# A two-layer mixer trunk on one core: layers written out, transposes and row statistics a tile later, the first two tiles of a layer block by block

## Chip, cores and metric

One NeuronCore of a Trainium2 chip. The metric is the device time of one execution in microseconds. Before the change it is 1993.5 us, the median of three runs (1992.83 to 1997.98).

## What is computed

A decoder trunk of two layers on 512 tokens of 1024 channels, float32. Cut to what matters:

```python
for l in range(2):
    h = rms_norm(x, g_mix[l])
    z = h @ w_in[l]                               # 1024 x 10752
    qa, ka, va, ga, ub, vb, qc, kc, vc, gates = split_cols(z)
    ya = retention(rotary(qa), rotary(ka), va)    # 4 heads, chunks of 128
    ya = silu(ga) * rms_normalize(ya) * ret_norm_g[l]
    yb = spatial_gating(gelu(ub), gelu(vb), ...)  # 4 groups, chunks of 128
    qc, kc = rms_normalize(qc) * q_gain, rms_normalize(kc) * k_gain
    # 4 heads x 3 dilation groups; the groups' outputs are weighted by
    # their softmax denominators
    outs, lses = dilated_window_attention(qc, kc, vc, (128,1),(512,4),(2048,16))
    yc = sum(softmax(lses) * outs)
    gt = sigmoid(gates)
    merged = gt[0]*(ya @ w_branch[l,0]) + gt[1]*(yb @ w_branch[l,1]) + gt[2]*(yc @ w_branch[l,2])
    x = x + merged @ w_o[l]
    h = rms_norm(x, g_ffn[l])
    gate, up = split(h @ w_gate_up[l])            # 2 x 2816
    x = x + (silu(gate) * up) @ w_down[l]
```

## The kernel before

Everything is held transposed, channels on partitions and the 512 tokens along the free dimension. An output tile is 128 channels by 512 tokens, one PSUM bank; `TILES` lists the tiles of a layer in the order in which they are made, and `BLOCKS[i]` the 128x128 weight blocks of tile i (8 for most, 4 for a branch projection, 11 for a down projection). Float32 precision comes from three float32r matmuls for each block: the weight's high part by the input's high part, the weight's high part by the input's low part, and the weight's low part by the input's high part. The function `main(base, i, first, end)` of TensorE issues blocks first to end of tile i. Tiles use the two `main_bank`s in turn, so the first block of tile i waits for `tile_stored` of tile i-2, the eviction of that tile by VectorE.

Weights come in slabs of 8 blocks (512 KB). SP loads a slab into one of three `raw` buffers, ScalarE rounds it to `w_high` (L838), VectorE subtracts to get `w_low` (L1005). There are three slots for split slabs. A layer's first two slabs are split ahead of it; slab 2 is split in the steps behind tile 0 (`split_low` stands behind the eviction there).

`schedule()` writes one list of steps for a layer, `STEPS`, by hand: for each tile its `main`, then `pre[i]`, the eviction `evac`, the low parts of slabs, then `post[i]`. Each engine walks through the same list and does its share of each step, in order; semaphores with a number for each step tie the engines together. So the list sets the order of the work on each engine. TensorE, ScalarE and VectorE run the list inside a hardware loop over the two layers (`Fori`), with semaphore values relative to a register; SP has a loop of its own.

The steps that matter here, for an attention head h whose first tile is t (tiles t to t+2 are its keys, t+3 to t+5 its queries, t+6 to t+8 its values, and t+9 is the next head's first):

- `rowstat`, `rowstd`: sums of squares of the keys over a column of ones on TensorE, the root on ScalarE; `rowinv` is VectorE's reciprocal (L1160), `rowscale` its product.
- `scores` on TensorE at t+7 and t+8, `expo` on ScalarE and VectorE.
- `gather`, `swap`: row maxima and sums are written to DRAM and read back in the other order of tokens (by SP's queue, L598 to L608).
- `weigh` (in `pre[t+10]`; for the last head in `post[t+9]`): VectorE waits for the pairs (L1209), works out the weights of the groups and multiplies the probabilities (up to L1226).
- `ptrans` (L776), `pv`, `high yc`, `low yc`: TensorE transposes the probabilities, multiplies by the values, and the result is split into high and low parts.

A retention head has `rscore`, `rpv`, `ocopy`, `square`, `split_sq`, `rowstat r`, `rowstd r`, `rowinv r`, `rowscale r` and `high yr` in the same way.

At the start of a layer and of its feed-forward half the input h = x * gain is used unscaled, and 1/rms of each token (`norm_rstd`) is multiplied in at the eviction. Its chain is: squares on ScalarE, their sum (on GpSimd for the first norm, L544), `stat` on TensorE, `rstd` (root on ScalarE, reciprocal on VectorE, L1152), `bcast` on TensorE (L742), `keep_rstd` on VectorE (L1064), then the eviction of the first tile. Before the change `stat` stands behind six of the eight blocks of the first tile and `bcast` behind the last one.

Of the kernel before, what the change touches and what calls it, by code (L numbers as in the profile page):

```python
# [31 lines left out]
DEPTH = 2  # L32
EPS = 1e-6
HEADS = 4
N_GROUP = 3
D_FF = 2816
KT = D_MODEL // P
# [7 lines left out]
RAW_SLOTS = 3  # L45
# [38 lines left out]
TILES = tiles_of_layer()  # L84
# [15 lines left out]
STRIDE = 16 * SLABS  # L100
# [7 lines left out]
               for s in range(SLABS)]  # L108

SPLIT_AHEAD = 2  # L110


PROJECTION_EVENTS = []
# [43 lines left out]
def schedule():  # L157
    pre = {i: [] for i in range(len(TILES))}
    post = {i: [] for i in range(len(TILES))}
    for h in range(HEADS):  # L160
        t = AT["k", h, 0]
        for j in range(N_GROUP):

            post[t + j] += [("square", "ck", h, j), ("split_sq", "ck", h, j)]

            pre[t + (1, 4, 4)[j]] += [("rowstat", "ck", h, j), ("rowstd", "ck", h, j)]
            post[t + 3 + j] += [("rowinv", "ck", h, j), ("rowscale", "ck", h, j)]

            post[t + 3 + j] += [("square", "cq", h, j)]
            pre[t + 4 + j] += [("stat", "cq", h, j)]  # L170
            if j > 0:
                pre[t + 7 + j] += [("vtrans", "v", h, j)]
        pre[t + 6] += [("rstd", "cq", h)]
        pre[t + 7] += [("scores", h, 0), ("scores", h, 1), ("expo", h, 0), ("vtrans", "v", h, 0)]
        pre[t + 8] += [("scores", h, 2), ("scores", h, 3), ("expo", h, 1)]
        post[t + 8] += [("gather", h), ("swap", h)]
        if h < HEADS - 1:
            pre[t + 10] += [("weigh", h)]
        pre[t + 11] += [("ptrans", h, 0), ("ptrans", h, 1)]
        pre[t + 12] += [("ptrans", h, 2), ("pv", h, 0), ("ptrans", h, 3)]  # L180
        pre[t + 13] += [("pv", h, 1), ("pv", h, 2), ("high", "yc", h), ("low", "yc", h)]
    for h in range(HEADS):
        t = AT["rq", h]
        post[t] += [("rotate", "rq", h)]
        if h == 0:

            post[t] += [("weigh", HEADS - 1)]
        post[t + 1] += [("rotate", "rk", h)]
        pre[t + 3] += [("vtrans", "rv", h)] + [("rscore", h, m) for m in range(2)]
        pre[t + 4] += [("rscore", h, m) for m in range(2, BLK)]  # L190
        pre[t + 5] += [("rpv", h), ("ocopy", h), ("square", "r", h), ("split_sq", "r", h)]
        pre[t + 6] += [("rowstat", "r", h), ("rowstd", "r", h)]
        post[t + 6] += [("rowinv", "r", h)]
        post[t + 7 + (h == HEADS - 1)] += [("rowscale", "r", h), ("high", "yr", h), ("low", "yr", h)]
    t = AT["sv", 0]
    for c in range(HEADS):
        pre[t + c + 1] += [("vtrans", "sv", c)]
    post[t + 4] += [("lnvar",)]
    for b in range(BLK):
        post[t + 5 + b] += [("ln", b)]  # L200
    for g in range(HEADS):
        post[AT["gate", 0, 2 + 2 * g] if g < 3 else AT["gate", 1, 0]] += [("mix", g), ("high", "ys", g), ("low", "ys", g)]
    for n in range(KT):
        post[AT["proj", 1, n]] += [("high", "m", n), ("low", "m", n)]

        for tile, which in ((AT["wo", n], 1), (AT["down", 1, n], "next")):
            post[tile] += [("high", "h", which, n), ("low", "h", which, n), ("square", "n", which, n)]
            if n > 0:
                post[tile] += [("sumsq", "n", which, n)]
            if n == KT - 1:  # L210
                pre[tile] += [("load_sqrt",)]
    for half in range(2):
        for j in range(FF_HALF):
            post[AT["fup", half, j]] += [("high", "f", half, j), ("low", "f", half, j)]


    post[AT["down", 1, KT - 2]] += [("fill_split",), ("split_high", "next", 0), ("split_low", "next", 0)]
    pre[AT["down", 1, KT - 1]] += [("split_high", "next", 1), ("split_low", "next", 1)]

    pre[AT["down", 1, 0]] = [("fill_ahead",)] + pre[AT["down", 1, 0]]  # L220

    steps, split = [], SPLIT_AHEAD
    for i in range(len(TILES)):
        if i in AFTER_NORM:

            w = AFTER_NORM.index(i)
            steps += [("main", i, 0, NORM_AT), ("stat", "n", w), ("rstd", "n", w), ("main", i, NORM_AT, KT),
                      ("bcast", "n", w), ("keep_rstd", w)]
        else:
            steps.append(("main", i, 0, len(BLOCKS[i])))  # L230
        todo = []
        while split < PART_SLOTS or (split < SLABS and FIRST_USE[split - PART_SLOTS + 1] <= i + 1
                                     and LAST_BLOCK[SLOT_BEFORE[split]][0] <= i):
            todo.append(split)
            split += 1

        for s in todo:
            steps.append(("split_high", s))
            if FIRST_USE[s] <= i:
                steps.append(("split_low", s))  # L240
        steps += pre[i] + [("evac", i)] + [("split_low", s) for s in todo if FIRST_USE[s] > i] + post[i]
    assert split == SLABS
    return steps

NORM_AT = KT - 2
AFTER_NORM = (AT["k", 0, 0], AT["fgate", 0, 0])
STEPS = schedule()

# [45 lines left out]
def build(nc, x_in, weights, gain_first, vecs, spatial, rows, rotation, decay, masks, ident_in, pairs_dram, out):  # L296
    with ExitStack() as ctx:  # L297
# [99 lines left out]
        tile_stored = signal("tile_stored", keys("evac"))  # L397
# [48 lines left out]
        out_stored = ctx.enter_context(nc.semaphore("out_stored"))  # L446
        x_loaded = [ctx.enter_context(nc.semaphore(f"x_loaded{n}")) for n in range(KT)]

        def layer_base(eng, layer):


            base = eng.snap(layer * STRIDE)
            eng.get_value_cache().nocache = True
            return base

        def by_phase(dst, src, other, permuted):

            if not permuted:
# [97 lines left out]
        def _(sp):  # L556
            def load(base, s, row_of):
                slot = s % RAW_SLOTS
                sp.dma_start(raw[:, slot, :, :].rearrange("p a n -> p (a n)"),
                             weights[bass.ds(row_of, 1)].rearrange("a p n -> (a p) n")).then_inc(  # L560
                    raw_loaded[slot].sem, 16)
# [50 lines left out]
                                                    for h in range(1, HEADS)}  # L612

            sp.dma_start(first_gain[:, :], gain_first).then_inc(first_gain_loaded, 16)
            for n in range(KT):
                sp.dma_start(xT[:, n, :], x_in[:, n, :]).then_inc(x_loaded[n], 16)
                if n == 1:
                    load(0, 0, 0)
            sp.dma_start(ident[:, :], ident_in).then_inc(ident_loaded, 16)
            for s in range(1, RAW_SLOTS):  # L620
                load(0, s, s)
            sp.dma_start(mask_bits[:, :, :], masks).then_inc(tables_loaded, 16)
            sp.dma_start(rot[:, :, :], rotation).then_inc(tables_loaded, 16)
            load_spatial(0)
            with sp.Fori(0, DEPTH) as layer:
                base = layer_base(sp, layer)

                sp.wait_ge(low_ready.sem, low_ready.at(base, "h", 0, KT - 1))
                load_vecs(layer)
                for s in range(RAW_SLOTS, SLABS + RAW_SLOTS):  # L630
# [37 lines left out]
        def _(pe):  # L668
# [5 lines left out]
            seen_inputs = set()  # L674

            def main(base, i, first, end):

                if i >= 2 and first == 0:
                    pe.wait_ge(tile_stored.sem, tile_stored.at(base, i - 2))
                o, blocks = main_bank[i % 2], BLOCKS[i]  # L680
                for n in range(first, end):
                    s, place, k = blocks[n]
# [41 lines left out]
                    pe.wait_ge(score_taken.sem, score_taken.at(base, *S_USERS[n - 2]))  # L724
                return score_bank[n % 2]

            with pe.Fori(0, DEPTH * STRIDE, STRIDE) as base:
                pe.get_value_cache().nocache = True
                for kind, *key in STEPS:
                    key = tuple(key)  # L730
                    if kind == "main":
# [29 lines left out]
                    elif kind == "scores":  # L761
                        h, u = key
# [63 lines left out]
        def _(act):  # L826
# [20 lines left out]
            act.activation(sqrt_out[:, :], eps[:, :], ACT.Sqrt)  # L847

            act.wait_ge(first_gain_loaded, 16)
            for n in range(KT):  # L850
                act.wait_ge(x_loaded[n], 16)
                high_of_x(h_high[:, n, :], n, first_gain)
                if n >= 2:
                    act.wait_ge(summed.sem, summed.at(0, "n", 0, max(n - 2, 1)))
                act.activation(sq[:, n % 2, :], xT[:, n, :], ACT.Square).then_inc(squared.sem, 1)
                if n == 1:
                    split(0, 0)
            for s in range(1, SPLIT_AHEAD):
                split(0, s)
            with act.Fori(0, DEPTH * STRIDE, STRIDE) as base:  # L860
                act.get_value_cache().nocache = True
                for kind, *key in STEPS:
                    key = tuple(key)
                    if kind == "split_high":
# [130 lines left out]
        def _(dve):  # L995
# [12 lines left out]
            def low_of_x(dst, high, n, gain):  # L1008

                dve.scalar_tensor_tensor(halves(dst), parted(xT[:, n, :]), gain[:, n:n + 1], halves(high), ALU.mult,  # L1010
                                         ALU.subtract).then_inc(low_ready.sem, 1)

            dve.wait_ge(first_gain_loaded, 16)
            for n in range(KT):
                dve.wait_ge(high_ready.sem, high_ready.at(0, "h", 0, n))
                low_of_x(h_low[:, n, :], h_high[:, n, :], n, first_gain)
                if n == 1:
                    split(0, 0)
            for s in range(1, SPLIT_AHEAD):
                split(0, s)  # L1020
            with dve.Fori(0, DEPTH * STRIDE, STRIDE) as base:
                dve.get_value_cache().nocache = True
                chained = [0]

                def chain(ins):
# [349 lines left out]
```

## Time and profile before

| what | value |
|---|---|
| median of three runs | 1993.5 us |
| the profiled execution | 1989.74 us |
| its span, first to last instruction | 1988.0 us |
| mean granted TensorE clock in it | 0.995 of full |
| TensorE busy | 1946.7 us, 98% |
| VectorE busy | 1137.6 us, 57% |
| ScalarE busy | 777.2 us, 39% |
| GpSimd busy | 11.0 us, 1% |
| DMA | 192.02 MB, mean 97 GB/s |

The busy table tells which engine the span belongs to. A busy TensorE is an engine with matmuls under way; its lost time shows in the table of waits, as the idle time in front of an instruction and what ended it, and in the starts of the matmuls in the timeline, which are 0.2155 us apart for 512 columns at the full clock. The chain that ended last covers only the last two microseconds here, so it says nothing of the middle. Records with "PE" are matmuls, with "DVE" VectorE, "ACT" ScalarE, "POOL" GpSimd.

### The profile page before, as it was taken

The numbers are of one execution on the slowest core, as the hardware profiler recorded it, in microseconds if no ns is written. First come the engines' busy times: TensorE is split into PE (matmuls) and PEld (weight loads), VectorE is DVE, ScalarE is ACT, GpSimd is POOL, SyncE is SP. The second block draws the span as 40 slices with busy tenths as digits, with TensorE's granted clock in tenths as the row PEclk, the third lists the DMA queues.
The fourth block names the chain that finished last, engine by engine and source line by source line (L and its number), as shares of the span: only waits on it lengthen the run. The fifth ranks groups of instructions, "written<-read, shape, count | busy, mean of one in ns | idle before, by whom it ended". The sixth has DMA issues, their size and how long they took to land. (4 is left out here: it accounts for less than half of the span.)

```text
span 1988.0 us, 27744 instructions
## 1 busy us (share of the span) xinstructions
PE 1946.7 (98%) x9368; PEld 1698.1 (85%) x9368; DVE 1137.6 (57%) x1516; ACT 777.2 (39%) x1090; POOL 11.0 (1%) x11
## 2 busy tenths in 40 slices
PE   7999999999999999999999999999999999999999
PEld 6888888888888888888878888888888888888888
DVE  6666667645656554345465566576465665534455
ACT  4444443434334432233335444444333444322334
POOL 2000000000000000000000000000000000000000
PEclk9999999999999999999999999999999999999999
DMA  5222222233332332323322222222333332333333
GB/s 184 77 80 74 75 75 95 81 106 96 96 127 96 96 106 87 115 97 106 96 93 85 65 75 85 65 96 91 97 100 101 118 105 93 100 99 103 106 97 127
DMA packets 65474, 192.02 MB, mean 97 GB/s; under 512 B 17200, under 2 KB 17456, under 8 KB 65328
## 3 DMA queue, kind: packets, MB, share of 16 engines
q1 hardware_dynamic: 65328, 190.17, 30.0%
q8 instruction: 80, 1.31, 0.3%
q14 instruction: 66, 0.54, 0.1%
HBM read 187.98 MB, written 2.16 MB: 96 GB/s over the span
## 5 line engine op out<-in xcount | busy, mean ns | idle before, releaser
L672 PE MATMUL bank<-h_high,w_high 128*128 128x512 f32 x2048 | 791.0, 386 | 15.1 <-DVE w_low L1005 11.0
L672 PE MATMUL bank<-h_low,w_high 128*128 128x512 f32 x2048 | 780.3, 381 | 0.0
L672 PE MATMUL bank<-h_high,w_low 128*128 128x512 f32 x2048 | 779.6, 381 | 0.0
L838 ACT ACTIVATE w_high<-raw 128x1024 fp32r<-128x1024 f32 x342 | 360.9, 1056 | 928.8 <-PE bank L672 927.0
L1005 DVE TENSOR_TENSOR w_low<-raw,w_high 128x1024 fp32r<-128x1024 f32 x342 | 417.8, 1225 | 66.0 <-ACT w_high L838 49.4
L672 PEld LDWEIGHTS bank<-h_high,w_high 128*128 128x128 f32 x2048 | 389.8, 190 | 71.3 <-issue 16.7
L672 PEld LDWEIGHTS bank<-h_high,w_low 128*128 128x128 f32 x2048 | 389.6, 190 | 56.0
L672 PEld LDWEIGHTS bank<-h_low,w_high 128*128 128x128 f32 x2048 | 389.6, 190 | 54.4
L672 PE MATMUL bank<-in_high,w_high 128*128 128x512 f32 x672 | 255.3, 380 | 0.4 <-DVE in_low L1139 0.4
L672 PE MATMUL bank<-in_low,w_high 128*128 128x512 f32 x672 | 254.7, 379 | 0.0
L672 PE MATMUL bank<-in_high,w_low 128*128 128x512 f32 x672 | 254.7, 379 | 0.0
L1088 DVE TENSOR_TENSOR scaled<-bank,norm_rstd 128x512 f32<-128x512 f32 x164 | 119.2, 727 | 166.3 <-PE bank L672 165.2
L672 PEld LDWEIGHTS bank<-in_high,w_high 128*128 128x128 f32 x672 | 127.0, 189 | 19.7 <-DVE in_low L1139 1.2
L672 PEld LDWEIGHTS bank<-in_high,w_low 128*128 128x128 f32 x672 | 127.0, 189 | 18.0
L672 PEld LDWEIGHTS bank<-in_low,w_high 128*128 128x128 f32 x672 | 127.0, 189 | 17.9
L1110 DVE TENSOR_TENSOR xT<-bank,xT 128x512 f32<-128x512 f32 x48 | 33.2, 692 | 147.4 <-PE bank L672 147.4
L1117 DVE TENSOR_TENSOR tmp<-bank,norm_rstd 128x512 f32<-128x512 f32 x44 | 30.4, 692 | 137.6 <-PE bank L672 137.6
L951 ACT ACTIVATE in_high<-prod 128x512 fp32r<-128x512 f32 x76 | 67.8, 893 | 89.9 <-DVEq L1107 33.6
L672 PE MATMUL bank<-work 128*128 128x128 f32 (+2 forms) x496 | 78.0, 305 | 0.0
L1139 DVE TENSOR_TENSOR in_low<-prod,in_high 128x512 fp32r<-128x512 f32 x76 | 63.0, 829 | 23.3 <-ACT in_high L951 23.3
L672 PEld LDWEIGHTS bank<-work 128*128 128x128 f32 x496 | 65.7, 191 | 6.2 <-issue 3.8
L897 ACT ACTIVATE work<-scaled 128x512 f32<-128x512 f32 x108 | 66.7, 617 | 5.3 <-DVE scaled L1088 5.1
(108 smaller groups left out, 1086.3 us busy)
## 6 DMA issues: line engine op xcount, KB each, us to landing
raw<-weights SPq DMA_DIRECT2D x343, 512.0 KB, 3.4
row<-rows SPq DMA_DIRECT2D x3, 768.0 KB, 4.7
xT<-x_t SPq DMA_DIRECT2D x8, 256.0 KB, 6.7
decay_sb<-decay SPq DMA_DIRECT2D x8, 256.0 KB, 3.9
out_t<-xT SPq DMA_DIRECT2D x8, 256.0 KB, 5.6
sgw<-spatial SPq DMA_DIRECT2D x3, 256.0 KB, 2.7
rot<-rotation SPq DMA_DIRECT2D x1, 512.0 KB, 8.7
pairs_by_token<-pairs SPq DMA_DIRECT2D x16, 4.0 KB, 4.9
```

Of the source, the lines that this page charges most:

```text
L672: return pe.matmul(o, w, m, start=start, stop=stop)
L838: act.activation(w_high[:, PART_SLOT[s], :, :], raw[:, s % RAW_SLOTS, :, :], ACT.Copy).then_inc(part_high_w.sem, 1)
L897: act.activation(dst, src, func).then_inc(activated.sem, 1)
L951: act.activation(halves(parts(key)[0]), parted(src), ACT.Copy).then_inc(high_ready.sem, 1)
L1005: dve.tensor_tensor(w_low[:, PART_SLOT[s], :, :], raw[:, s % RAW_SLOTS, :, :], w_high[:, PART_SLOT[s], :, :], ALU.subtract).then_inc(part_ ...
L1088: dve.tensor_tensor(*operands, ALU.mult).then_inc(tile_stored.sem, 1)
L1110: dve.tensor_tensor(xT[:, t[-1], :], src, xT[:, t[-1], :], ALU.add).then_inc(tile_stored.sem, 1)
L1117: chain(dve.tensor_tensor(tmp[:, :], src, norm_rstd[:, :], ALU.mult))
L1139: dve.tensor_tensor(halves(lo), parted(src), halves(hi), ALU.subtract).then_inc(low_ready.sem, 1)
```

## The change

Four edits. The loops over layers of all engines are written out in Python. `ptrans`, `pv` and the split of `yc` stand one tile later, as do the first row statistic of a head's keys and the retention steps from `rpv` on. At the start of a layer the blocks of its first two tiles alternate, and `stat`, `rstd` and `bcast` follow behind all sixteen; at the feed-forward half the second tile's blocks are put between these steps. At the kernel's start SP loads slab 0 ahead of x and slab 1 behind the first block of x, and the splits follow that order. `weigh` and the eviction order are not touched.

```diff
-            pre[t + (1, 4, 4)[j]] += [("rowstat", "ck", h, j), ("rowstd", "ck", h, j)]
+            pre[t + (2, 4, 4)[j]] += [("rowstat", "ck", h, j), ("rowstd", "ck", h, j)]
...
             pre[t + 10] += [("weigh", h)]
-        pre[t + 11] += [("ptrans", h, 0), ("ptrans", h, 1)]
-        pre[t + 12] += [("ptrans", h, 2), ("pv", h, 0), ("ptrans", h, 3)]
-        pre[t + 13] += [("pv", h, 1), ("pv", h, 2), ("high", "yc", h), ("low", "yc", h)]
+        pre[t + 12] += [("ptrans", h, 0), ("ptrans", h, 1)]
+        pre[t + 13] += [("ptrans", h, 2), ("pv", h, 0), ("ptrans", h, 3)]
+        pre[t + 14] += [("pv", h, 1), ("pv", h, 2), ("high", "yc", h), ("low", "yc", h)]
...
-        pre[t + 5] += [("rpv", h), ("ocopy", h), ("square", "r", h), ("split_sq", "r", h)]
-        pre[t + 6] += [("rowstat", "r", h), ("rowstd", "r", h)]
-        post[t + 6] += [("rowinv", "r", h)]
-        post[t + 7 + (h == HEADS - 1)] += [("rowscale", "r", h), ("high", "yr", h), ("low", "yr", h)]
+        pre[t + 6] += [("rpv", h), ("ocopy", h), ("square", "r", h), ("split_sq", "r", h)]
+        pre[t + 7] += [("rowstat", "r", h), ("rowstd", "r", h)]
+        post[t + 7] += [("rowinv", "r", h)]
+        post[t + 8] += [("rowscale", "r", h), ("high", "yr", h), ("low", "yr", h)]
...
             w = AFTER_NORM.index(i)
-            steps += [("main", i, 0, NORM_AT), ("stat", "n", w), ("rstd", "n", w), ("main", i, NORM_AT, KT),
-                      ("bcast", "n", w), ("keep_rstd", w)]
-        else:
+            if w == 0:
+                steps += [("main", j, k, k + 1) for k in range(KT) for j in (i, i + 1)]
+                steps += [("stat", "n", w), ("rstd", "n", w), ("bcast", "n", w), ("keep_rstd", w)]
+            else:
+                steps += [("main", i, 0, KT), ("main", i + 1, 0, STAT_AT), ("stat", "n", w), ("rstd", "n", w),
+                          ("main", i + 1, STAT_AT, BCAST_AT), ("bcast", "n", w), ("keep_rstd", w),
+                          ("main", i + 1, BCAST_AT, KT)]
+        elif i - 1 not in AFTER_NORM:
             steps.append(("main", i, 0, len(BLOCKS[i])))
...
-NORM_AT = KT - 2
+STAT_AT, BCAST_AT = 3, KT - 1
...
             sp.dma_start(first_gain[:, :], gain_first).then_inc(first_gain_loaded, 16)
+            load(0, 0, 0)
             for n in range(KT):
                 sp.dma_start(xT[:, n, :], x_in[:, n, :]).then_inc(x_loaded[n], 16)
-                if n == 1:
-                    load(0, 0, 0)
+                if n == SECOND_SLAB_AT:
+                    load(0, 1, 1)
             sp.dma_start(ident[:, :], ident_in).then_inc(ident_loaded, 16)
-            for s in range(1, RAW_SLOTS):
+            for s in range(SPLIT_AHEAD, RAW_SLOTS):
                 load(0, s, s)
...
                 if i >= 2 and first == 0:
                     pe.wait_ge(tile_stored.sem, tile_stored.at(base, i - 2))
+                elif base > 0 and first == 0:
+                    pe.wait_ge(tile_stored.sem, tile_stored.at(base - STRIDE, len(TILES) - 2 + i))
...
-            with pe.Fori(0, DEPTH * STRIDE, STRIDE) as base:
-                pe.get_value_cache().nocache = True
+            for base in range(0, DEPTH * STRIDE, STRIDE):
+                seen_inputs.clear()
...
             act.wait_ge(first_gain_loaded, 16)
+            split(0, 0)
             for n in range(KT):
...
-                if n == 1:
-                    split(0, 0)
-            for s in range(1, SPLIT_AHEAD):
-                split(0, s)
-            with act.Fori(0, DEPTH * STRIDE, STRIDE) as base:
-                act.get_value_cache().nocache = True
+                if n == SECOND_SLAB_AT:
+                    split(0, 1)
+            for base in range(0, DEPTH * STRIDE, STRIDE):
```

`SECOND_SLAB_AT` is 0. VectorE's start and loop are changed as ScalarE's, SP's loop over layers in the same way.

## Rows read from the trace of the kernel before

**Rows 1.** The page's first part, busy us, share of the span, instructions.

```profile
PE 1946.7 (98%) x9368; PEld 1698.1 (85%) x9368; DVE 1137.6 (57%) x1516; ACT 777.2 (39%) x1090; POOL 11.0 (1%) x11
```

**Rows 2.** TensorE's waits: line, waited for: us in total, times, longest.

```profile
PE bank L776 <- DVE work L1226: 17.1, 8, 4.0
PE bank L672 <- DVE w_low L1005: 11.0, 1, 11.0
...
PE bank L672 <- DVE work L544: 2.1, 2, 1.1
```

**Rows 3.** Timeline of VectorE, first head: start us, us, instruction, idle before, releaser.

```profile
90.85 0.17 DVE L1209 TENSOR_TENSOR shift<-pairs 128x8 f32<-128x8 f32 x1 [5.47 <-DMA pairs<-pairs_by_token]
...
93.50 1.29 DVE L1226 TENSOR_TENSOR work<-work,factor 128x512 f32<-128x512 f32 x2
94.71 1.06 DVE L1091 TENSOR_TENSOR work<-bank,norm_rstd 128x512 f32<-128x512 f32 x1
```

**Rows 4.** Timeline of TensorE, first head.

```profile
92.47 0.38 PE L672 MATMUL bank<-h_low,w_high 128*128 128x512 f32 x1
92.69 0.38 PE L672 MATMUL bank<-h_high,w_low 128*128 128x512 f32 x1
94.92 0.98 PE L776 MATMUL bank<-identity,work 128*128 128x128 f32 x7 [1.86 <-DVE work L1226]
95.90 0.48 PE L672 MATMUL bank<-h_high,w_high 128*128 128x512 f32 x1
```

**Rows 5.** Timeline of all engines, last head of the second layer.

```profile
1269.20 0.68 DVE L1088 TENSOR_TENSOR scaled<-bank,norm_rstd 128x512 f32<-128x512 f32 x1
...
1270.71 0.77 PE L672 MATMUL bank<-h_high,w_high 128*128 128x512 f32 x1
```

**Rows 6.** Timeline of TensorE, transposes that wait for nothing.

```profile
101.18 0.60 PE L776 MATMUL bank<-identity,work 128*128 128x128 f32 x4
101.62 1.73 PE L672 MATMUL bank<-work 128*128 128x128 f32 x14
```

**Rows 7.** Busy us (instructions) by stretch; PEclk is the granted clock.

```profile
95.00:100.00 5.00, 5.00 (x26) 4.28 (x27) 4.67 (x6) 4.05 (x7) 0.00 (x0) 1.00 0.35 103
...
220.50:225.50 5.00, 5.00 (x18) 4.00 (x19) 4.67 (x6) 4.03 (x7) 0.00 (x0) 0.66 0.34 108
...
1269.50:1274.50 5.00, 5.00 (x19) 4.34 (x20) 4.94 (x8) 1.09 (x2) 0.00 (x0) 0.66 0.29 105
```

**Rows 8.** Timeline of TensorE at the turn of the layer loop.

```profile
997.90 0.38 PE L672 MATMUL bank<-in_high,w_low 128*128 128x512 f32 x1
1002.43 0.48 PE L672 MATMUL bank<-h_high,w_high 128*128 128x512 f32 x1 [4.15 <-issue]
...
1008.10 0.95 PE L672 MATMUL bank<-ones,work 128*128 128x1 f32 x8
...
1010.29 0.60 PE L742 MATMUL bank<-identity,rs 128*128 128x128 f32 x4
1010.64 0.46 PE L672 MATMUL bank<-h_high,w_high 128*128 128x512 f32 x1
```

**Rows 9.** Timeline of VectorE behind the first statistic of the second layer.

```profile
1009.38 0.18 DVE L1152 RECIPROCAL rs<-std 128x4 f32<-128x4 f32 x1 [8.21 <-ACT std L937]
1010.92 0.69 DVE L1064 COPY norm_rstd<-bank 128x512 f32<-128x512 f32 x1 [1.36 <-PE bank L742]
...
1012.02 0.69 DVE L1091 TENSOR_TENSOR work<-bank,norm_rstd 128x512 f32<-128x512 f32 x1
1012.63 2.35 DVE L1005 TENSOR_TENSOR w_low<-raw,w_high 128x1024 fp32r<-128x1024 f32 x2
```

**Rows 10.** Timeline of GpSimd at the start.

```profile
6.81 1.30 POOL L544 TENSOR_TENSOR work<-sq 128x512 f32<-128x512 f32 x1 [6.36 <-ACT sq L855]
10.81 10.24 POOL L544 TENSOR_TENSOR work<-work,sq 128x512 f32<-128x512 f32 x6 [2.69 <-ACT sq L855]
```

**Rows 11.** Timeline of TensorE at the end of the first layer's tile 1.

```profile
31.72 0.38 PE L672 MATMUL bank<-h_high,w_low 128*128 128x512 f32 x1
```

More of the change, by code:

```diff
@@ L110 @@
 SPLIT_AHEAD = 2
+SECOND_SLAB_AT = 0
 PROJECTION_EVENTS = []
@@ L447, in build @@
         x_loaded = [ctx.enter_context(nc.semaphore(f"x_loaded{n}")) for n in range(KT)]
[L449 to L454, printed above, removed]
         def by_phase(dst, src, other, permuted):
@@ L624, in _ @@
             load_spatial(0)
-            with sp.Fori(0, DEPTH) as layer:
-                base = layer_base(sp, layer)
+            for layer in range(DEPTH):
+                base = layer * STRIDE
                 sp.wait_ge(low_ready.sem, low_ready.at(base, "h", 0, KT - 1))
@@ L1011, in low_of_x @@
                                          ALU.subtract).then_inc(low_ready.sem, 1)
+            split(0, 0)
             dve.wait_ge(first_gain_loaded, 16)
@@ L1016, in _ @@
                 low_of_x(h_low[:, n, :], h_high[:, n, :], n, first_gain)
[L1017 to L1022, printed above, removed]
+                if n == SECOND_SLAB_AT:
+                    split(0, 1)
+            for base in range(0, DEPTH * STRIDE, STRIDE):
                 chained = [0]
```

## The prediction

> **What bounds the kernel.** The page's busy table comes first: TensorE is busy for 98% of the span and its weight loads overlap it [rows 1], so the end moves when TensorE's queue gains or loses time, and with little else. VectorE (57%) and ScalarE (39%) matter only where TensorE waits for them. So the second view is that of TensorE's waits [rows 2]: 17.1 us in front of the attention transposes of L776 (8 times: four heads, two layers), 2 x 1.1 us for the sum of squares of the second norm (the 11.0 us before the first matmul is the load phase); at the turn of the layer loop 4.15 us more [rows 8]. Everything else is a dense row of matmuls 0.2155 us apart (one pair is 92.69 - 92.47 = 0.22 [rows 4]; 0.2155 is the mean over a tile's 24); where nothing is waited for, moving a step changes nothing. The third view is the timeline round each of these waits, and the fourth the granted clock behind them.
>
> **Part 1, the transposes a tile later, looked at as a queue.** Write t for the first tile of a head. Before: weigh(h) stands in VectorE's order ahead of the eviction of tile t+10. TensorE runs tile t+11, then the seven transposes ptrans 0 and 1 (they wait for weigh), then tile t+12, whose first matmul waits for tile_stored(t+10), as there are two main banks. The diff moves ptrans and pv, and leaves weigh and this second wait where they are. In the first head the pairs come back from DRAM at 90.85, the last multiply of weigh ends at 94.79, and the eviction of t+10 runs from 94.71 to 95.77 [rows 3]. TensorE has its last matmul at 92.69, the transposes at 94.92, and tile t+12 at 95.90 [rows 4]: that is 0.13 us after the eviction, not after the transposes. The transposes filled a gap that the eviction would have left anyway. With them gone from there, TensorE waits for the same 95.77 and starts t+12 at 95.90 again, and the seven transposes are now paid in a dense stretch. Four of them cost 101.62 - 101.18 = 0.44 us there, 0.11 each [rows 6], so seven cost 0.77 us; 8 x 0.77 = +6.2 us. What comes back: where the main matmul had waited for the transposes and not for the eviction, it now starts earlier. In the eighth head the eviction ends at 1269.88 and the matmul came at 1270.71 instead of about 1270.01 [rows 5], 0.7 us; the sixth head gives about 0.45 and the fourth 0.15 in the same way, the other five nothing. Net: +6.2 - 1.3 = **+4.9 us**, with ends +3 (the moved steps also fill small gaps) and +6.5.
>
> **The clock behind these gaps.** The idle stretch of TensorE gets longer, since transposes no longer break it: first head from 92.69 + 0.22 to 94.92 = 2.0 us before, to 95.90 = 3.0 us after [rows 4]. Over the eight heads (first and last in [rows 4, 5]) the stretches are 1.6 to 2.4 us before and one of 4.2, and 2.6 to 3.2 and one of 5.1 after. Behind three of the eight the granted clock fell: 0.66 in the five microseconds behind the third head, with 18 matmuls started where a fast stretch has 26, and the same behind the sixth and the eighth, the last of the three [rows 7]. That costs 8 x 0.2155 = 1.7 us each. So of the seven short stretches two fell, and the two longest that I can lay beside them, 4.2 us before the sixth head and 4.15 us at the loop's turn [rows 8], fell both (0.43 us from matmul to matmul behind the turn, 18 of them from 1002.43 to 1008.10 where a fast stretch takes 3.9 us). For stretches of 3 us I take 6 or 7 of eight. The run that was profiled is 1989.7 us where the median is 1993.5; as 1.7 us is the step, I take the median to have about two more such falls than the profile, five. The change then adds 1.5 x 1.7 = **+2.6 us**; bounds 0 (none more) and 5 x 1.7 = +8.5 (all eight against the profile's three). The Trainium skill, "TensorE: Matmul & The Clock Gate" (the section on why this matters for your kernels), says that idle gaps between bursts of matmuls send the clock to half, which speaks against this edit; by it alone every head would fall and the sum would be about 3 us higher. The trace agrees for the two longest gaps and not for five of the eight in front of L776.
>
> **Part 2, the layers written out.** At the turn TensorE's last matmul starts at 997.90 and the next at 1002.43, 4.15 us of it with nothing to wait for [rows 8]. This goes. But a new wait comes in its place, because both first tiles now end before the statistic, and no matmul is left to run while the norm's factor is worked out; tile 2 needs tile_stored(0), and slab 2's low part, which VectorE makes behind that eviction. Worked out: first matmul about 998.3; the first block of tile 1 waits for the last eviction of the old layer (new wait; it ends at 999.0, so 999.15); 45 matmuls x 0.2155 = 9.7, statistic at 1008.85. Behind it, by the distances of before [rows 8, 9]: statistic 1008.10, reciprocal 1009.38 + 0.18, broadcast 0.13 later, copy 0.63 behind the broadcast, eviction 1.10 behind the copy's start (1012.02 - 1010.92), 0.61 to the low parts, of which the first takes 1.2, 0.13 to TensorE: 1.46 + 0.13 + 0.63 + 1.10 + 0.61 + 1.2 + 0.13 = 5.3 us. Tile 2 starts at 1014.1. Before, tile 1 started at 1010.64 and took 24 x 0.2155, so tile 2 could start at 1015.8 (the row statistic between them is paid in both). Gain 1.7 us at the full clock. Yet the gap is 5.3 - 0.8 us with four short transposes in it, longer than those behind which the clock fell, and one fall costs 1.7. Together **0**, ends -1.7 and +0.5. The Trainium skill, "Runtime: NRT & Kernel Launch" (Instruction fetch mechanics), says that a taken branch out of the fetched pages stalls an engine until its target is fetched, where straight code is fetched ahead; the 4.15 us row agrees. By that rule alone the part would give -4.2 us. Within a layer, some 4,700 matmuls of straight code, the trace shows no such gap, so I take the longer program to cost nothing.
>
> **Part 3, the start.** Before, slab 0 lies behind two blocks of x; now slabs 0 and 1 lie ahead of the second. GpSimd's first add starts at 6.81, its other six take 10.24 us from 10.81, 1.71 each, and end at 21.05 [rows 10]; they hold the statistic. Between the two lies slab 0: its landing and its split on ScalarE. After, both slabs land before x1, and ScalarE makes both w_high before x1's square. So the first add comes where the second stood, and a little later, about 11.4 (slab 1 is half a megabyte more, less what x1 to x3 took), the second one add and one square behind it, 13.6, and the last ends at 23.9. TensorE meanwhile does 48 matmuls instead of 18, the first of them twice as far apart as the rest, like the 18 in five microseconds of [rows 7], and is through at about the same time or a little later: statistic at 24.6. Plus 5.3 = 29.9 for tile 2, and one fall of the clock, 1.7: 31.6. Before, tile 1's last matmul stood at 31.72, so it ended at 31.93 [rows 11]. **-0.3 us**, ends -2.5 and +2.5, as neither the landing times nor the clock in this order can be read from the trace.
>
> **Part 4, the rest.** At the second norm (two times) the wait of 1.1 us for the sum [rows 2] is filled with three blocks of the next tile. But only three matmuls (0.65 us) now follow the broadcast, while copy, eviction and hand-over take 2.4 us after its start: a new gap of about 1.3 us before the third tile. 0, ends -0.5 and +0.5 each. Row statistics a tile later (one of ck, all of r, with rpv, ocopy, the square and rowinv) showed no wait before and move into tiles where VectorE still has room: four tiles of a retention head hold some 21 us of its work for 24 us of TensorE. 0 to +1. SP's slab 3 is released by the last low part of h, about 2 us later than before at the start, and lands before it is split: 0.
>
> **Sum.** +4.9 + 2.6 + 0 - 0.3 + 0 = +7.2 us. The profiled execution has 1988.0 us span and 1989.7 in all; without the allowance of two falls for the median it would give 1988.0 + 4.9 + 3.5 x 1.7 - 0.3 = 1998.6 of span, some 2000.3 in all. On the median of 1993.5 the sum gives 2000.7. A measurement of this kernel can tell about 0.3%, 6 us, from no change, so the forecast lies just past that bound.
>
> **Rivals.** *Same:* the clock falls no more often than before, and both first-tile gaps keep it: 4.9 - 1.7 - 2 = +1.2, 1994.7. For it: five of the eight gaps of about 2 us kept the clock. Against it: the two long ones lost it. The rest of the likeliest case's low end lies here too. *Faster:* the wait does go, because the eviction of t+10 is not what holds tile t+12. Then 18.4 us of idle before L776 and three falls (4.3) go, and the turn's gap with its 1.7: about -24, 1969. It decides at one point: whether the eviction ends more than 0.1 us before weigh does. For it speaks only that the wait is booked on weigh in [rows 2]; against it that the eviction starts as weigh ends, and that t+12 starts 0.13 behind it [rows 3, 4]. *Slower still:* the clock falls in all eight heads and the start comes at its upper end: 4.9 + 3 x 1.7 + 2.5 = +12.5, 2006. *It doesn't do what it says:* the transposes do move; what doesn't go is the wait, and that is the forecast.
>
> **Chances.** Forecast (1997 to 2003) 0.52, same-case 0.28, faster 0.08, slower still 0.12. Of the forecast's 0.52, 0.12 lies within 0.3%. So faster 0.08, same 0.40, slower 0.52. The range 1993 to 2008 leaves out the faster case and the tails.
>
> **What would show it.** Right: the first matmul of tile t+12 is booked on the eviction (L1091, or L1088 in the last head) and comes 0.13 us behind it, with idle stretches near 3 us; L776 has no wait; half-clock stretches behind more than three heads; no 4.15 us issue gap; about 3.5 us idle behind each first statistic. Wrong: no idle in front of t+12; a clock that stays at full speed behind 3 us of idle; a first statistic before 22 or after 27 us.

## The result and the profile after

The change makes the kernel slower by 0.4%: 2005.03 us, the median of six runs (2003.11 to 2009.47), against 1995.63 us (1992.83 to 1999.72, six runs) before. The ratio is 1.0041, its 95% interval 1.0022 to 1.0060. Ratios here and below are worked out from all runs, so they can differ from the quotient of the two medians (here 1.0047), by 0.0013 at most. The profiled execution took 2003.11 us, its span is 2001.3 us against 1988.0.

The same matmul of an output tile can be looked up in both timelines, as the tiles and their order are the same outside the first two of a layer:

| where | before | after | after - before |
|---|---|---|---|
| tile 3 of layer 1 begins | 37.58 | 36.29 | -1.3 |
| last matmul of layer 1 | 997.90 | 1005.25 | +7.4 |
| tile 3 of layer 2 begins | 1021.56 | 1029.91 | +8.4 |
| second `w_o` tile of layer 2 begins | 1603.73 | 1617.07 | +13.3 |
| last matmul | 1984.31 | 1997.69 | +13.4 |

So the start gains 1.3 us, the turn of the layers costs 1.0, and the attention and retention heads cost 8.6 us in layer 1 and 5.0 in layer 2. The second norms and all of the feed-forward halves change by less than 0.1 us.

First the waits of TensorE in the kernel after, in the columns of [rows 2]:

```profile
PE bank L671 <- DVE work L1088: 17.8, 6, 3.4
PE bank L671 <- DVE h_low L1009: 9.0, 4, 8.4
PE bank L671 <- DVE scaled L1085: 7.3, 4, 3.4
PE bank L671 <- DVE w_low L1004: 6.1, 2, 3.2
PE bank L759 <- ACT work L979: 1.6, 2, 0.8
PE bank L743 <- DVE rs L1149: 1.3, 2, 0.7
```

The 17.1 us in front of the transposes (L776 there) are gone, and 17.8 us stand in front of ordinary matmuls, ended by the evictions (L1088; L1085 for the last head of a layer, with 1.7 us of the second norms in it). Three waits are new: 6.1 us for slab 2's low part behind the first statistics, 1.3 us of the broadcasts there for the reciprocal (L743), and 1.6 us of value transposes (L759). The 9.0 us (L1009) are mostly the load phase.

The timeline of all engines at the first head, to be laid beside [rows 3, 4]:

```profile
90.19 0.17 DVE L1206 TENSOR_TENSOR shift<-pairs 128x8 f32<-128x8 f32 x1 [5.91 <-DMA pairs<-pairs_by_token]
...
91.37 0.40 PE L671 MATMUL bank<-in_low,ones_r 128*128 128x512 f32 x1
...
92.85 1.29 DVE L1223 TENSOR_TENSOR work<-work,factor 128x512 f32<-128x512 f32 x2
94.06 1.02 DVE L1088 TENSOR_TENSOR work<-bank,norm_rstd 128x512 f32<-128x512 f32 x1
...
95.13 0.80 PE L671 MATMUL bank<-h_high,w_high 128*128 128x512 f32 x1 [3.37 <-DVE work L1088]
```

Tile t+12 starts 0.05 us behind the eviction of t+10 (94.06 + 1.02 = 95.08). TensorE has been idle for 3.4 us by the profile's brackets, where it was 1.9 before. (The brackets count from the modelled end of the last matmul. Counted from 0.22 us behind its start, as in the prediction and for all stretches given in the text below, the two are 3.5 and 2.0.)

The granted clock behind the gaps of the first, third, fifth and eighth head, in the columns of [rows 7]; the other four answer in the same way (0.66 to 0.68):

```profile
95.00:100.00 5.00, 4.87 (x16) 4.04 (x17) 3.84 (x5) 4.80 (x7) 0.00 (x0) 0.68 0.31 105
...
224.50:229.50 5.00, 4.50 (x14) 3.77 (x15) 4.21 (x5) 4.43 (x6) 0.00 (x0) 0.66 0.33 105
...
1088.00:1093.00 5.00, 4.52 (x14) 3.79 (x15) 4.18 (x5) 4.45 (x6) 0.00 (x0) 0.66 0.33 105
...
1282.00:1287.00 5.00, 4.93 (x15) 4.02 (x16) 4.94 (x8) 0.00 (x0) 0.00 (x0) 0.66 0.37 108
```

It fell in all eight heads; before it fell in three.

TensorE's timeline at the turn, beside [rows 8]:

```profile
1005.25 0.38 PE L671 MATMUL bank<-in_high,w_low 128*128 128x512 f32 x1
1005.93 0.45 PE L671 MATMUL bank<-h_high,w_high 128*128 128x512 f32 x1 [0.31 <-PEq L514]
...
1016.37 0.95 PE L671 MATMUL bank<-ones,work 128*128 128x1 f32 x8
1017.97 0.62 PE L743 MATMUL bank<-identity,rs 128*128 128x128 f32 x4 [0.66 <-DVE rs L1149]
1021.78 0.77 PE L671 MATMUL bank<-h_high,w_high 128*128 128x512 f32 x1 [3.18 <-DVE w_low L1004]
1022.34 0.63 PE L671 MATMUL bank<-h_low,w_high 128*128 128x512 f32 x1
1022.76 0.63 PE L671 MATMUL bank<-h_high,w_low 128*128 128x512 f32 x1
```

The 4.15 us of issue became 0.31. Behind the statistic tile 2 comes 5.41 us later, and its matmuls are 0.43 us apart up to 1026.6, twice the 0.2155 of the full clock.

The new wait in front of the value transposes, all engines:

```profile
296.60 0.93 PE L777 MATMUL bank<-identity,work 128*128 128x128 f32 x7
296.86 1.06 ACT L839 ACTIVATE w_high<-raw 128x1024 fp32r<-128x1024 f32 x1 [8.94 <-PE bank L671]
297.82 0.96 ACT L979 ACTIVATE work<-bank 128x384 f32<-128x384 f32 x2
298.35 0.66 PE L759 MATMUL bank<-identity,scaled 128*128 128x128 f32 x4 [0.82 <-ACT work L979]
```

In the last head of a layer ptrans now meets vtrans of the first retention head in one step. There are two turn banks, so vtrans waits until ScalarE has copied the first transposes, and ScalarE does a slab's split (1.06 us) first.

### The profile page after: what moved, and what is told of

Same layout as the page of the kernel before. It is cut to its first block and busy times, and to the rows that moved or that the text cites. A ratio compares the mean times of both kernels' runs of the same rounds, so it can differ in the third digit from the quotient of the medians.

```text
span 2001.3 us, 23535 instructions
## 1 busy us (share of the span) xinstructions
PE 1954.2 (98%) x9368; PEld 1701.9 (85%) x9368; DVE 1136.0 (57%) x1516; ACT 777.4 (39%) x1090; POOL 11.4 (1%) x11
## 5 line engine op out<-in xcount | busy, mean ns | idle before, releaser
L671 PE MATMUL bank<-h_high,w_high 128*128 128x512 f32 x2048 | 796.6, 389 | 40.6 <-DVE work L1088 17.8
L1085 DVE TENSOR_TENSOR scaled<-bank,norm_rstd 128x512 f32<-128x512 f32 x164 | 118.8, 724 | 172.0 <-PE bank L671 171.4
```

What stands on the lines that cost most here:

```text
L671: return pe.matmul(o, w, m, start=start, stop=stop)
L1085: dve.tensor_tensor(*operands, ALU.mult).then_inc(tile_stored.sem, 1)
```

## The experiments

The runs below went to three other chips, on which the kernel before takes 1982 to 1984 us, some 12 us less than on the first. So each is given as a ratio to the kernel before on its own chip.

**The transposes alone.**

```diff
-        pre[t + 11] += [("ptrans", h, 0), ("ptrans", h, 1)]
-        pre[t + 12] += [("ptrans", h, 2), ("pv", h, 0), ("ptrans", h, 3)]
-        pre[t + 13] += [("pv", h, 1), ("pv", h, 2), ("high", "yc", h), ("low", "yc", h)]
+        pre[t + 12] += [("ptrans", h, 0), ("ptrans", h, 1)]
+        pre[t + 13] += [("ptrans", h, 2), ("pv", h, 0), ("ptrans", h, 3)]
+        pre[t + 14] += [("pv", h, 1), ("pv", h, 2), ("high", "yc", h), ("low", "yc", h)]
```

> The kernel before with one edit: ptrans, pv and the split of yc a tile later, in all heads; loops, norms, start and retention as before. My theory (tile t+12 waits for the eviction behind weigh, transposes paid in a dense stretch, clock lost behind all heads): idle in front of tile t+12 of about 3 us in 8 places, L776 without a wait, half clock behind 7 or 8 heads, 10 to 14 us slower than the kernel before. Rival (the loss comes from the first tiles, the start or the retention steps): within 3 us of the kernel before, or faster as the 17.1 us wait goes.

Measured: 2001.04 us against 1982.62, ratio 1.0099 (1.0065 to 1.0132). TensorE's waits:

```profile
PE bank L672 <- DVE work L1091: 14.9, 6, 3.7
...
PE bank L672 <- DVE scaled L1088: 3.8, 2, 2.2
...
PE bank L672 <- DVE in_low L1139: 3.5, 4, 1.6
```

A loss as large as the whole change's is in this edit; no wait is left at the transposes, and the evictions hold tile t+12. Two things were not as expected. The clock fell behind only three heads of this profile, with idle of 1.6 to 3.8 us. And 3.5 us are new: retention's first `rpv` waits for the last `yc` (L1139), which had moved towards it. That part of the loss belongs to the edit in this form and not to the change, which moves retention too.

**The transposes back.**

```diff
-        pre[t + 12] += [("ptrans", h, 0), ("ptrans", h, 1)]
+        pre[t + 11] += [("ptrans", h, 0), ("ptrans", h, 1)]
...
```

> The kernel after with that one edit undone: ptrans, pv and the split of yc at t+11 to t+13 again, all else as after. My theory: 10 to 14 us faster than after, so within 3 us of the kernel before, with waits of 17 to 18 us in front of the transposes and half clock behind about 3 to 5 heads. Rival (other parts carry the loss): less than 4 us faster than after.

Measured: 2011.93 us, ratio 1.0137 (1.0101 to 1.0174), slower than after (1.0080 below), against theory and rival alike:

```profile
PE bank L777 <- DVE work L1223: 17.4, 8, 2.8
PE bank L671 <- ACT work L979: 14.8, 6, 2.6
```

The first line is as expected. The second is new: the next head's row statistic stays at its new place behind tile t+11, so it follows ptrans 0 and 1 directly and waits for a turn bank, 2.5 us at six heads. So the statistic at its new place needs the transposes to have left theirs. The reverse doesn't hold: in the run of the transposes alone the statistic stood at its old place and waited for nothing. Undoing one of two coupled edits says nothing of either.

**The gap filled.** Twelve matmuls of no use in each gap, to hold the clock:

```diff
+        pre[t + 11] += [("keep_busy", h)]
...
+                    elif kind == "keep_busy":
+                        h, = key
+                        pe.wait_ge(score_taken.sem, score_taken.at(base, "scores", h, 3))
+                        o = score_bank[S_USERS.index(("scores", h, 2)) % 2]
+                        for n in range(12):
+                            matmul(o[:, :], ones_r[:, :], h_high[:, n % KT, :], True, True)
```

> The kernel after with 12 extra matmuls of 512 columns in each of the eight gaps in front of tile t+12 (ones times a block of h, into a score bank that nobody reads then), 2.6 us of the 3 us that TensorE idles there. They change no result. It prices the clock by itself. My theory: the gaps' length is set by VectorE and stays, the clock no longer falls behind the eight heads, so 8 x 1.7 = 13.6 us less than after, about 1991.5. Rival (the clock falls for another reason, or its falls cost nothing because something else waits there): the same as after, or up to 1 us longer.

Measured: 1988.66 us, ratio 1.0024 (1.0008 to 1.0040). The kernel after has 1.0080 on a chip of the same kind of speed (below), so 96 extra matmuls take off about 0.0056 x 1983 = 11 us. Laid matmul beside matmul with that profile of the kernel after, it ends 12.1 us earlier. Busy time by stretch behind the first and the eighth head:

```profile
93.00:98.00 5.00, 5.00 (x24) 4.30 (x23) 4.78 (x6) 3.77 (x5) 0.00 (x0) 1.00 0.30 101
...
1270.00:1275.00 5.00, 5.00 (x25) 4.37 (x24) 4.21 (x6) 0.00 (x0) 0.00 (x0) 1.00 0.33 105
```

The clock holds behind all eight, so idle was what let it fall. The price is 11 to 12 us for eight falls, 1.4 to 1.5 us each and not 1.7. "TensorE: Matmul & The Clock Gate" of the Trainium skill (its part 1, on the clock gate) says that activity releases the throttle. This run agrees, with the clock at 1.00 behind the filled gaps.

**Weigh behind the eviction.**

```diff
-            pre[t + 10] += [("weigh", h)]
+            post[t + 10] += [("weigh", h)]
...
-        if h == 0:
-            post[t] += [("weigh", HEADS - 1)]
         post[t + 1] += [("rotate", "rk", h)]
+        if h == 0:
+            post[t + 1] += [("weigh", HEADS - 1)]
```

> The kernel after with weigh one place later in the step list: behind the eviction of tile t+10 instead of ahead of it (last head: behind the eviction and rotation of its rk tile). Transposes stay at t+12. My theory: the eviction is what held tile t+12; the 24.8 us of idle in front of t+12 and the eight falls of the clock (13.6) go, about 38 us less than after, near 1967. Rival (the wait moves on with weigh: the transposes at t+12 or the eviction of t+11 become late): some of the eight places keep 1 us or more, and less than 25 us is gained.

Measured: 1964.71 us, ratio 0.9897 (0.9862 to 0.9933). Against the kernel after (1.0080) that is 36 us by the ratios and 35 by the medians, against my 38. None of the eight gaps is left. Timeline of all engines at the first head:

```profile
85.20 1.09 DVE L1088 TENSOR_TENSOR work<-bank,norm_rstd 128x512 f32<-128x512 f32 x1 [1.87 <-PE bank L671]
...
88.61 0.17 DVE L1206 TENSOR_TENSOR shift<-pairs 128x8 f32<-128x8 f32 x1 [1.04 <-DMA pairs<-pairs_by_token]
...
90.65 0.38 PE L671 MATMUL bank<-h_high,w_high 128*128 128x512 f32 x1
...
91.27 1.29 DVE L1223 TENSOR_TENSOR work<-work,factor 128x512 f32<-128x512 f32 x2
...
93.08 1.06 DVE L1088 TENSOR_TENSOR work<-bank,norm_rstd 128x512 f32<-128x512 f32 x1
...
95.83 0.93 PE L777 MATMUL bank<-identity,work 128*128 128x128 f32 x7
```

VectorE evicts t+10 first (85.20) and waits for the pairs afterwards, and tile t+12 begins at 90.65 without a wait. Weigh ends at 92.6, the transposes come at 95.83 and wait for nothing. At their old place, ahead of tile t+12, they would have come at about 90.6 and waited some 2 us: an estimate from these rows, as no run has weigh moved and the transposes where they were.

**All moved steps alone.** The kernel before with the transposes, the row statistic and retention a tile later, as in the diff of the change.

> The kernel before with all the steps that the change moves a tile later (ptrans, pv and yc, the first row statistic of the keys, retention from rpv on), and nothing else. In the two runs with ptrans moved by itself the other moved steps met it on a turn bank or waited for yc, so they belong together. My theory: seven transposes paid at each head and the gaps kept, 4.9 us, the vtrans wait of 0.8 us twice, and 0 to 8.5 us of clock: 6 to 15 us slower than the kernel before, about 3 us of idle in front of t+12. Rival (the moved steps cost nothing by themselves and the loss lies in the first tiles and the turn): within 3 us.

Measured: 1998.16 us against 1982.23, ratio 1.0078 (1.0050 to 1.0105), 16 us by the medians. TensorE's waits:

```profile
PE bank L672 <- DVE work L1091: 15.0, 6, 3.0
...
PE bank L672 <- DVE scaled L1088: 4.6, 2, 2.7
...
PE bank L758 <- ACT work L980: 1.7, 2, 0.8
```

This is the clean half of the change: just above the upper end of what I expected. It is as slow as the transposes alone, by intervals that overlap (1.0050 to 1.0105 and 1.0065 to 1.0132). The clock fell behind six of the eight heads, and not behind the fifth and the eighth, which were idle 2.5 and 2.1 us. Here are the third, which was idle 2.6 us, and the fifth:

```profile
225.00:228.00 3.00, 3.00 (x8) 2.37 (x8) 2.84 (x4) 2.97 (x5) 0.00 (x0) 0.50 0.45 126
...
1087.00:1090.00 3.00, 3.00 (x16) 2.63 (x15) 2.84 (x4) 2.97 (x4) 0.00 (x0) 1.00 0.49 156
```

**All moved steps back.** The kernel after with these three edits undone.

> The kernel after with all moved steps back where they were before: what is left is the loops written out, the first tiles in turn and the order of the start. My theory, by the two profiles: start -1.8 us, turn +1.1, second norms -0.2, so within 3 us of the kernel before. Rival (these parts carry the loss): 6 us or more slower than the kernel before.

Measured: 1989.19 us, ratio 1.0029 (1.0016 to 1.0041), 7 us more than before, the rival's size. But this is again a coupled edit. The row statistic of the keys now follows tile 1, whose matmuls are done long before tile 0 is evicted. TensorE's timeline and waits:

```profile
29.52 0.79 PE L671 MATMUL bank<-in_high,ones_r 128*128 128x512 f32 x1 [4.57 <-DVE in_low L1153]
```

```profile
PE bank L671 <- DVE in_low L1153: 9.7, 4, 4.8
```

Instead of 3 us it is idle for 4.6 to 4.8 behind each first broadcast (both by the brackets). With the statistic a tile later, as in the change, that gap is 1.6 us shorter, twice. So this run is an upper bound for the first tiles and the start, and it doesn't settle them by itself.

**The layers written out alone.** All three loops and SP's as Python loops, with the wait for the last evictions; nothing else.

> The kernel before with the layers written out and nothing else: norms, start and all steps as before. My theory: the 4.15 us at the turn go and nothing takes their place, as the statistic has six blocks ahead of it and two behind; the clock no longer falls there (1.7 us): 4 to 6 us faster than the kernel before. Rival (the longer program costs fetches, or the wait for the last evictions takes the place of the 4.15 us): within 2 us of it.

Measured: 1982.62 us against 1982.23, ratio 1.0000 (0.9988 to 1.0012). The rival's number, though its reasons aren't there. TensorE at the turn in this run, and then in the kernel before, on another chip (the next run):

```profile
994.52 0.38 PE L665 MATMUL bank<-in_high,w_low 128*128 128x512 f32 x1
995.20 0.45 PE L665 MATMUL bank<-h_high,w_high 128*128 128x512 f32 x1 [0.30 <-PEq L509]
```

```profile
991.64 0.38 PE L672 MATMUL bank<-in_high,w_low 128*128 128x512 f32 x1
996.43 0.48 PE L672 MATMUL bank<-h_high,w_high 128*128 128x512 f32 x1 [4.42 <-issue]
```

**The kernel before again**, unchanged:

> The kernel before itself, unchanged, for a profile on the chip of the later runs, where it takes 1982 us and not 1995. It is to say why writing out the layers alone gave 1.000. Theory 1 (the turn was saved and as much was lost elsewhere): 4.2 us of issue at the turn here too, and about 4 us less than in the written-out kernel at the heads' waits or in half-clock stretches. Theory 2 (on this chip the turn costs little): a turn well under 4 us.

Measured: ratio 1.0001 (0.9988 to 1.0014), which is how far two measurements of one kernel differ. Matmul beside matmul, the written-out kernel gains 5.8 us from the end of layer 1 to tile 1 of layer 2, the 4.1 and one fall of the clock. It had lost 2.9 us before that and loses another 2.5 after it, in places that the edit doesn't touch: the first statistic waits 3.6 us for GpSimd instead of 1.9, and the clock falls once more at the start, once at the second norm of layer 1 and once more in the heads of layer 2. So theory 1 holds in these two profiles, which are of two chips. Why the medians, and not only these two executions, come out equal is open.

**The kernel after again**, unchanged:

> The kernel after itself, unchanged, on the chip of the later runs. My theory (the two halves add): ratio to before 1.008 to 1.013, as the moved steps alone gave 1.0078 and the other parts 1.0029. Rival (one half hides the other, for example less clock lost together than apart): under 1.006, as in the first measurement's 1.0041.

Measured: 2001.11 us, ratio 1.0080 (1.0063 to 1.0097). At the low end of my bracket, above the first chip's 1.0041. The falls are the same on both chips, eight of eight; of the kernel before the profile has one head with a fall here, three there. What differs is mostly the kernel before: 11 us between the chips by the medians, where the kernel after differs by 4.

**No first-tile gap.** The version with weigh behind the eviction, with the norms and the start of the kernel before:

```diff
-            if w == 0:
-                steps += [("main", j, k, k + 1) for k in range(KT) for j in (i, i + 1)]
...
+            steps += [("main", i, 0, NORM_AT), ("stat", "n", w), ("rstd", "n", w), ("main", i, NORM_AT, KT),
+                      ("bcast", "n", w), ("keep_rstd", w)]
```

> A version built from what the runs showed: steps moved and weigh behind the eviction as in e4, layers written out, but both norms and the start as in the kernel before. My theory: e4 pays 3.2 to 3.5 us of idle and 3.4 to 6.8 us of half clock behind each layer's first statistic, which the old norm doesn't; against that the old start brings tile 2 some 4 us later, at 31.9 instead of 28. So 4 to 8 us less than e4: ratio to the kernel before 0.985 to 0.988. Rival (the first tiles in turn are a gain once the heads are mended): not faster than e4's 0.9897.

Measured: 1962.34 us, ratio 0.9895 (0.9874 to 0.9917). That misses the 4 to 8 us: 2.4 us less by the medians, and the ratios can't be told apart. By the two profiles the turn gives 7.0 us, but the start loses 1.5, and each second norm costs 1.7 us, as the clock fell behind both waits of 1.2 us. Busy time by stretch behind them:

```profile
648.50:651.50 3.00, 3.00 (x10) 2.35 (x10) 0.18 (x1) 0.58 (x2) 0.00 (x0) 0.50 0.00 0
1618.00:1621.00 3.00, 3.00 (x9) 2.35 (x9) 0.18 (x1) 0.49 (x2) 0.00 (x0) 0.50 0.03 5
```

**The second norm as in the change**, all else as in the last version (so `main(i+1)` in three pieces round `stat` and `bcast` at the feed-forward half only):

> The version without the first-tile gap, with one part of the change put back: the statistic of the second norm in the midst of the next tile's blocks. Theory by the distances of the trace: the wait of 1.2 us for the sum becomes a gap of 1.0 us in front of the third tile, no gain by itself; the clock fell twice behind the long one (648 and 1618 us), so 0 to 3.5 us less than the version without it (1962.3, ratio 0.9895). Rival (a gap is a gap): the same within 1 us.

Measured: 1960.12 us, ratio 0.9878 (0.9862 to 0.9895), the lowest of all. TensorE's waits are down to the load phase and four small ones:

```profile
PE bank L671 <- DVE w_low L1005: 10.7, 1, 10.7
PE bank L671 <- POOL work L544: 3.5, 1, 3.5
PE bank L671 <- DVE scaled L1087: 1.7, 2, 0.9
PE bank L759 <- ACT work L980: 1.6, 2, 0.8
```

In this profile the clock falls at 22.7 us and not again in the span, so the waits of 0.9 us cost less than those of 1.2. Against its own chip's kernel before it is 24.3 us faster, where the last version was 19.9 faster on its chip; the intervals of the two ratios overlap.

**The slabs first, tiles 0 and 1 not in turn,** else as the last version:

> The same with the start of the change (slab 0 ahead of x, slab 1 behind its first block), but tile 0 and 1 not in turn. Theory: TensorE starts 2 us earlier and then waits for GpSimd's sum, which the slabs push back by 1 to 2 us; the first statistic at 22.5 instead of 21.1, so 1 to 3 us more than e9. Rival (the early start pays by itself): 1 us or more less than e9.

Measured: 1961.52 us, ratio 0.9884 (0.9867 to 0.9900); the intervals of the two ratios overlap, though three of its four runs (1960.88 to 1962.09) lie above all of the last version's on the same chip (1958.91 to 1960.89). The profiles differ by 2.7 us, all of it before tile 1. GpSimd's adds begin at 9.72 instead of 6.67, so the sum is there at 22.0 instead of 20.8. The rival, that the early start pays by itself, is out.

## Why the prediction came out as it did

**The transposes (+4.9 us): right in its mechanism, and in its size on the first chip.** Tile t+12 waits for the eviction, on the trace of after, and the run with weigh behind the eviction takes that wait away. Take each head's stretch from the start of the last matmul ahead of the gap to the start of tile t+12: the eight sum to 28.5 us before, with the transposes within, and to 26.6 after; with 6.2 us for the transposes elsewhere that is +4.3. On the last chip the same sums are 22.5 and 24.6, so +8.3. The "faster" rival decided at whether the eviction ends before weigh; it doesn't. (Its price for three falls, 4.3 us, should be 3 x 1.7 = 5.1, which changes nothing.)

**A wait that I didn't see (0).** For each moved step I asked whether it had waited before, and not with whom it shares a bank at its new place. Two vtrans wait 0.8 us: +1.6.

**The clock in the heads (+2.6 on the median, +6 on the profile): mis-sized in number.** Six or seven falls were forecast, eight came; against the profile's three that is five more. The idle stretches were 2.4 to 3.5 us, and the one of 5.1 didn't come. I took 1.7 us for each, the filled gaps say 1.4 to 1.5. So about 7 us, and the two errors nearly cancel, which is luck. On the median I supposed five falls before; no run shows the median's falls, and that supposition stays untested.

**The turn (0, ends -1.7 and +0.5): failed, +1.0 us.** The chain behind the statistic was right (5.3 forecast, 5.41 in the trace) and so was the lost issue gap. The term that was mis-sized is the fall of the clock: "one fall costs 1.7", where tile 2's first eleven matmuls are at half clock, 4.8 us of them, which costs 2.4 us. The other 0.3 us: tile 2 starts 16.5 us behind the old layer's last matmul, not 16.2. In the kernel before a fall at this place was already in the comparison. The runs also split the turn: the loop written out gives 5.8 us there, and going back from the blocks in turn gives 7.0, so the order block by block takes back what the written-out loop gains.

**The start (-0.3): -1.3 by tile 3.** The statistic came at 22.69 instead of 24.6, right behind the last of the 48 matmuls, as the first add began at 9.70 and not at 11.4 and the sum was there at 22.36; tile 2 came at 27.85 instead of 29.9. The half clock behind it lasted to 33.1 and cost 2.6 us, where I had 1.7.

**The second norms (0): right,** under 0.1 us; the 1.1 us wait became a 0.9 us one before the third tile.

**The sum.** On its own profile the forecast was 1998.6 us of span, measured 2001.3: +1.6 for vtrans, +1.0 for the turn, +1 for the clock, -1 for the start. On the median +7.2 forecast, +9.4 measured on the first chip. The 2005.0 us lie above the forecast's own 1997 to 2003 and next to the 2006 of "slower still": of that rival's two conditions the eight falls held, and the late start didn't, and the kernel before itself went from 1993.5 to 1995.6 with three more runs. On the last chip it is +16.7 (2001.11 - 1984.42): some 4 us more at the transposes and some 3 for seven falls more instead of five, by its profiles. There the range of the forecast would have been too narrow, as it rested on one chip's kernel before.

## What to carry to other kernels

A wait that the table books on one step may hide a second one, ended by the same engine a moment later: before a step is moved away from its wait, look at what the next instruction of that engine waits for and where that stands in the releasing engine's order. Here the step to move was weigh, on VectorE; with it out of the eviction's way, a ratio of 1.0080 became 0.9897. Steps written by hand are coupled through banks, so half of a move can be worse than either end (1.0137 with the transposes back alone).

## What was not expected of the hardware

At the heads, an idle stretch of 2 us of TensorE lets the clock fall sometimes, one of 3 us always in these profiles: in the three profiles with all steps moved (22 of 24 heads) it fell behind every idle stretch of 2.6 us or more, and in the profile of the transposes alone one of 2.7 us passed without a fall. In the kernel before it fell behind 2.0, 2.1 and 4.2 us and not behind 2.4. At the second norms it fell behind waits as short as 1.2 us (in both layers without the first-tile gap, in one with the layers written out alone) and once behind 1.1 us (all moved steps alone), and not behind those of 0.9. So the length of the last idle stretch alone doesn't tell whether it falls; what else does is open.

A fall costs little by itself, 1.4 to 1.5 us, but the five more of the first chip's profile are some 7 us, more than the 4.9 us of the transposes that caused them. And the kernel before differs by 12 us between chips (1995.6 us against 1982 to 1984). The two profiles of it are 10.0 us apart: idle in front of its transposes of 17.1 us in one and 12.1 in the other, 2.2 us at the start up to tile 3, and about 3 for two falls more. VectorE waited 41.6 us for the pairs from DRAM in the one, 36.6 in the other. One profile on each chip doesn't show whether that is the chip or the execution.
